# Which engine makes the low parts of the weight slabs in the wide blocks: GpSimd every third, or VectorE all

## The chip, the cores and the metric

One Trainium2 chip, 8 cores, each working on its own 128 of the 1024 rows. A time is the device time of the slowest core in microseconds (us). TensorE, VectorE, ScalarE, GpSimd and SyncE appear in profile rows as PE (PEld for its weight loads), DVE, ACT, POOL and SP; a q behind a name means that engine's queue.

## The reference

One layer with two groups of heads over a shared input projection, everything in float32:

```python
proj = x @ w_in + b_in
qa, ka, va, ga, qb, kb, vb, gb, qi, ki, wi = split(proj)
ya = chunk_relpos_attention(qa, ka, va, rel_bias)        # 8 heads, a band of 9 chunks of 64
qb, kb, qi, ki = rope(...)
yb = indexed_sparse_attention(qb, kb, vb, qi, ki, wi, 256)
y = concat([ya * silu(ga), yb * silu(gb)]) @ w_out
ple = sigmoid(x @ w_pg + b_pg) * (p @ w_ple)
out = layer_norm(2 ** 0.25 * x + y + ple, ln_g, ln_b)
```

The sparse group scores keys with an indexer: `score = sum_h w_idx[h] * relu(q_idx[h] . k_idx / 8)` over 8 indexer heads; each query attends its 256 best keys.

## The kernel before

Each core holds x transposed (its own 128 rows and the rows it attends to) and streams all weights. A float32 product is made of three products of a high and a low part: high is a rounded copy (float32r), low is the rest. So a weight slab, 128 x 1024 elements, 512 KB, goes through four hands: SyncE fetches it into `raw` (5 buffers, `slab`, L531 to L554); ScalarE rounds it into `slab_hi` (`split_hi`, L828); VectorE (`split_lo`, L977) or GpSimd (L603) subtracts and writes `slab_lo`; TensorE multiplies (`product3`, L642). `slab_hi` and `slab_lo` have 4 buffers each. SyncE fetches slab n when the low part of slab n - 5 is made (`wait_lo`, L552), in order of n; ScalarE rounds slab n when TensorE is through with slab n - 4.

Slabs 0 to 31 are x and the first weights. From slab 32 on blocks follow in the order of `BLOCKS`. Key and value blocks (K0, V0, ... K7, V7: one head each) have 2 slabs and 8 steps of TensorE, a quarter of a slab each. Wide blocks have 8 slabs and one step for each slab: QI0 (slabs 36 to 43), QA0 (44 to 51), GA0 (52 to 59), later GA1 (68 to 75), QA1 (80 to 87), PG0 (92 to 99), GB0 (105 to 112), QB0 (117 to 124). PLE0 has one slab, 100. From `LATE_SLAB` = 129 (block QB1) on, `raw` has 11 buffers and VectorE makes every low part.

All engines walk through one list, `SCHEDULE`, written by hand in `make_schedule`. Each walks in its own queue, in order, and takes the steps that are its own. At each step of TensorE ("mm") a slab further ahead is split first: on ScalarE, VectorE and GpSimd, the loop `while done < lead(step)` splits slab m + 3 ahead of the stages that follow the step of slab m. `pool_splits(n)` says whose slab n is; `POOL_DONE`, `wait_lo` and the loops of VectorE and GpSimd read it. Before, GpSimd makes the low parts of all key and value slabs before slab 129 (32 of them) and of each wide slab with n % 3 = 2 (21).

The stages around slabs 36 to 63:

- after slab 43: evacuation of QI0 (VectorE, L1056: bank plus bias) and its rotation (L515 to L520, six operations on VectorE, each waiting for an earlier one)
- after slab 47: QI0's transpose (TensorE, L731), rounded by ScalarE (L834), low parts by VectorE (L983, two halves)
- "dots" 0 to 7, one for each indexer head, after slabs 49, 51, 53, 55, 57, 59 and two steps of K1 (slabs 60 and 61): four products of TensorE (L772, L773), Relu on ScalarE in place (L867), and `score += w * relu` on VectorE (L1150). TensorE's products for dots h wait for the sum of dots h - 1
- after slab 51 QA0's evacuation, after slab 55 its transpose, after slab 59 GA0's evacuation

In each value block from V1 on, the evacuation (L1215, L1216), the last low part of the probabilities (L983, `prob_t`) and TensorE's transpose of the value rows (L731) stand at its end, behind the split of slab m + 3, m being the block's last slab. VectorE also picks the 256 best keys in the key and value blocks (L1162, L1157). GpSimd's queue also issues the fetches of bias rows (L571) at the fourth slab of each biased block, and of the position bias (L576), and rotates the QB blocks.

Of the kernel before, what the change touches and what calls it, by code (L numbers as in the profile page):

```python
# [81 lines left out]
def kind(block):  # L82
    return block.rstrip("0123456789")
# [151 lines left out]
def pool_splits(n):  # L235

    if n < FIRST_ITEMS:
        return False
    if n >= LATE_SLAB:
        return False  # L240
    b = max((b for b in BLOCKS if FIRST_SLAB[b] <= n), key=FIRST_SLAB.get)
    return kind(b) in "KV" or n % 3 == 2


POOL_DONE = np.cumsum([pool_splits(n) for n in range(N_SLABS)]).tolist()


# [51 lines left out]
def build_program(nc, shapes):  # L299
# [96 lines left out]
    def wait_lo(eng, n):  # L396

        if pool_splits(n):
            eng.wait_ge(pool_lo_ok, POOL_DONE[n])
        else:  # L400
            eng.wait_ge(lo_ok, n + 1 - POOL_DONE[n])
# [129 lines left out]
    with es, nc.Block() as block:  # L531
# [33 lines left out]
        def _(pool):  # L565
# [32 lines left out]
            for step in SCHEDULE:  # L598
                while done < lead(step):
                    if pool_splits(done):  # L600
                        pool.wait_ge(hi_ok, done + 1)
                        for at, h, l in item_parts(done):
                            nc.gpsimd.tensor_tensor(l, raw_of(done)[:, at], f(h), ALU.subtract).then_inc(pool_lo_ok, 1)  # L603
                    done += 1
# [728 lines left out]
```

## Time and profile before

| what | value |
|---|---|
| median of 3 runs | 595.0 us (594.81 to 595.55) |
| the profiled execution | 594.82 us |
| its span, slowest core (core 5) | 593.0 us |
| spans of all cores | 581.0 to 593.0 us |
| busy: TensorE, VectorE, ScalarE, GpSimd | 559.4, 420.5, 276.9, 164.7 us |
| GpSimd low parts (L603) | 53, 130.0 us |

Rows give start and duration in us, engine, line, operation, output and inputs by name, shapes, the count, and in brackets the engine's idle time before it and what ended it. Rows of core 5 unless a group says otherwise.

### The profile page before, as it was taken

To read this page: it belongs to the slowest core of one execution; us is meant where nothing else is said; L and a number is where in the kernel's file an instruction comes from. 1 tells how busy PE (TensorE), PEld (TensorE's weight loads), DVE (VectorE), ACT (ScalarE), POOL (GpSimd) and SP (SyncE) were. 2 spreads that over 40 slices of the span, in tenths; PEclk is the share of its full clock that TensorE was granted. 3 is DMA by queue.
4 is the path that set the end of the run, shared out by engine and by line. 5 is a ranking of instruction groups with operands and counts; after the bars stand their busy time and mean duration, and the time that the engine had idled before them with its cause. 6 is when DMAs were issued, how large, how long until landed. Compare 5 with 4: busy or idle time off the path is not lost.

```text
span 593.0 us, 8513 instructions; the slowest of 8 cores (581.0 to 593.0 us)
## 1 busy us (share of the span) xinstructions
PE 559.4 (94%) x3292; PEld 511.2 (86%) x3292; DVE 420.5 (71%) x599; ACT 276.9 (47%) x393; POOL 164.7 (28%) x103
## 2 busy tenths in 40 slices
PE   5999899879899999999999999999989999999991
PEld 4999899667799998999989999989978788888881
DVE  3685662687443674875776876977459989999996
ACT  4555222656632234344244244153247677677770
POOL 2000711534631317318117127038302300100002
PEclk9999899989999999999999999999989999999997
DMA  7768663877522218429329328337149998999911
GB/s 198 217 180 253 216 206 102 259 238 224 164 73 72 81 40 254 159 72 272 110 75 297 118 80 271 103 125 247 63 140 309 312 360 275 265 329 324 311 72 71
DMA packets 32440, 111.74 MB, mean 188 GB/s; under 512 B 3872, under 2 KB 6064, under 8 KB 32016
## 3 DMA queue, kind: packets, MB, share of 16 engines
q1 hardware_dynamic: 30096, 102.32, 54.1%
q0 software_dynamic: 2304, 8.88, 5.2%
q8 instruction: 26, 0.43, 0.3%
q14 instruction: 14, 0.11, 0.1%
HBM read 110.13 MB, written 1.05 MB: 187 GB/s over the span
## 4 chain that ended last, share of the span: by engine, by line
PE 80%; DVE 11%; issue 3%; DMA 2%; ACT 2%; POOL 0%; SPq 0%; DVEq 0%; ACTq 0%
PE banks L642 72%; DVE slab_lo L977 5%; PE banks L731 3%; PE banks L808 3%; ACT slab_hi L828 1%; DMA raw<-in_w_slabs 1%; DMA raw<-in_x_t 1%; PE banks L809 1%; DVE prob_t L983 1%; DVE score L1150 1%; DVE row L1265 1%; PE banks L772 1%; DVE row L1253 1%; DVE stats L1051 0%; PE banks L773 0%
## 5 line engine op out<-in xcount | busy, mean ns | idle before, releaser
L603 POOL TENSOR_TENSOR slab_lo<-raw,slab_hi 128x1024 fp32r<-128x1024 f32 x53 | 130.0, 2463 | 260.6 <-ACT slab_hi L828 260.5
L828 ACT CAST slab_hi<-raw 128x1024 fp32r<-128x1024 f32 (+2 forms) x163 | 151.7, 944 | 88.2 <-PE banks L642 49.2
L977 DVE TENSOR_TENSOR slab_lo<-raw,slab_hi 128x1024 fp32r<-128x1024 f32 (+2 forms) x110 | 128.3, 1179 | 29.2 <-ACT slab_hi L828 18.5
L642 PE MATMUL banks<-slab_hi,x_hi 128*128 128x512 f32 (+2 forms) x352 | 137.7, 391 | 8.8 <-DVE slab_lo L977 4.9
L642 PE MATMUL banks<-slab_hi,x_lo 128*128 128x512 f32 (+2 forms) x352 | 133.1, 378 | 0.0
L642 PE MATMUL banks<-slab_lo,x_hi 128*128 128x512 f32 (+2 forms) x352 | 132.8, 377 | 0.0
L642 PE MATMUL banks<-x_hi,slab_hi 128*128 128x384 f32 (+1 forms) x512 | 121.4, 313 | 1.8 <-DVE masks_band L1011 1.8
L642 PE MATMUL banks<-x_lo,slab_hi 128*128 128x384 f32 (+1 forms) x512 | 119.9, 310 | 0.0
L642 PE MATMUL banks<-x_hi,slab_lo 128*128 128x384 f32 (+1 forms) x512 | 119.8, 310 | 0.0
L642 PEld LDWEIGHTS banks<-slab_hi,x_hi 128*128 128x128 f32 x352 | 67.3, 191 | 22.3 <-DVE slab_lo L977 6.9
L642 PEld LDWEIGHTS banks<-x_hi,slab_hi 128*128 128x128 f32 x512 | 80.4, 189 | 2.6 <-issue 2.0
L642 PEld LDWEIGHTS banks<-x_lo,slab_hi 128*128 128x128 f32 x512 | 79.8, 189 | 0.0
L642 PEld LDWEIGHTS banks<-x_hi,slab_lo 128*128 128x128 f32 x512 | 79.8, 189 | 0.0
L642 PEld LDWEIGHTS banks<-slab_hi,x_lo 128*128 128x128 f32 x352 | 67.5, 192 | 11.8
L642 PEld LDWEIGHTS banks<-slab_lo,x_hi 128*128 128x128 f32 x352 | 67.7, 192 | 9.3
L977 DVE TENSOR_TENSOR slab_lo<-x_home,slab_hi 128x1024 fp32r<-128x1024 f32 x40 | 48.3, 1218 | 5.8 <-ACT slab_hi L828 5.7
L834 ACT CAST prob_t<-banks 128x512 fp32r<-128x512 f32 (+1 forms) x34 | 17.4, 512 | 68.9 <-PE banks L731 68.9
L828 ACT CAST slab_hi<-x_home 128x1024 fp32r<-128x1024 f32 x40 | 41.7, 1052 | 10.8 <-PE banks L642 10.8
L983 DVE TENSOR_TENSOR prob_t<-banks,prob_t 128x512 fp32r<-128x512 f32 (+1 forms) x34 | 20.1, 591 | 29.7 <-ACT prob_t L834 29.6
L1162 DVE MAX8 best<-score 128x8 f32<-128x1024 f32 x32 | 39.2, 1224 | 2.2 <-DVE block_row L1056 0.6
L1157 DVE MATCH_REPLACE8 score<-best,score 128x1024 f32<-128x1024 f32 x32 | 38.7, 1208 | 0.0
L919 ACT ACTIVATE y_prob<-banks,low 128x640 f32<-128x640 f32 (+1 forms) x16 | 15.3, 958 | 34.0 <-DVE low L1084 34.0
(179 smaller groups left out, 583.5 us busy)
## 6 DMA issues: line engine op xcount, KB each, us to landing
raw<-in_w_slabs SPq DMA_DIRECT2D x132, 512.0 KB, 5.5
x_home<-in_w_slabs SPq DMA_DIRECT2D x40, 512.0 KB, 7.7
raw<-in_x_t SPq DMA_DIRECT2D x15, 512.0 KB, 4.8
bias_row<-in_b_rows POOLq DMA_DIRECT2D x13, 256.0 KB, 6.8
raw<-in_w_first SPq DMA_DIRECT2D x16, 164.0 KB, 3.8
row<-in_x_own POOLq DMA_DIRECT2D x1, 1024.0 KB, 10.4
toeplitz<-in_toep POOLq DMA_DIRECT2D x8, 128.0 KB, 4.1
kv_b<-in_ln_g POOLq DMA_DIRECT2D x1, 1024.0 KB, 12.7
```

The source lines that it names most:

```text
L603: nc.gpsimd.tensor_tensor(l, raw_of(done)[:, at], f(h), ALU.subtract).then_inc(pool_lo_ok, 1)
L642: last = nc.tensor.matmul(o, ll if p == 2 else lh, rl if p == 1 else rh, start=first and p == 0 and opens, stop=final and p == 2 and closes)
L731: last = nc.tensor.transpose(o, t, i)
L772: nc.tensor.matmul(s_ps[:, at], qi[odd][:, t, :], ki_hi[:, at], start=True, stop=False)
L808: nc.tensor.matmul(two(pv_ps[:, 0:2 * P]), vh, pt[:, i, :, :], start=i == 0, stop=False)
L828: last = nc.scalar.copy(h, raw_of(n)[:, at])
L834: last = nc.scalar.copy(dst, src)
L919: nc.scalar.activation(prob_of(h)[:, 0:tiles_of(h) * P], s_ps[:, score_cols(h)], ACT.Exp, bias=low[:], scale=-1.0, accum_out=total[:]).the ...
L977: last = nc.vector.tensor_tensor(l, raw_of(n)[:, at], f(h), ALU.subtract)
L983: last = nc.vector.tensor_tensor(dst, src, f(h), ALU.subtract)
L1157: nc.vector.match_replace(out=score[:], in_to_replace=best[:], in_values=score[:], imm_value=TAKEN).then_inc(picked, 1)
L1162: nc.vector.max(best[:], score[:]).then_inc(picked, 1)
```

## The change

GpSimd splits only slabs of key and value blocks; VectorE makes the low part of every slab of the wide blocks. The slabs that change hands are 38, 41, 44, 47, 50, 53, 56, 59 (QI0 to GA0), 68, 71, 74 (GA1), 80, 83, 86 (QA1), 92, 95, 98 (PG0), 107, 110 (GB0) and 119, 122 (QB0): 21.

```diff
@@ pool_splits(n) @@
     if n >= LATE_SLAB:
         return False
     b = max((b for b in BLOCKS if FIRST_SLAB[b] <= n), key=FIRST_SLAB.get)
-    return kind(b) in "KV" or n % 3 == 2
+    return kind(b) in "KV"
```

## Rows read from the trace of the kernel before

**Rows 1.** The page: busy us, share of the span, instructions.
```profile
PE 559.4 (94%) x3292; PEld 511.2 (86%) x3292; DVE 420.5 (71%) x599; ACT 276.9 (47%) x393; POOL 164.7 (28%) x103
```

**Rows 2.** The page: the chain that ended last, by engine and by line.
```profile
PE 80%; DVE 11%; issue 3%; DMA 2%; ACT 2%; POOL 0%; SPq 0%; DVEq 0%; ACTq 0%
PE banks L642 72%; DVE slab_lo L977 5%; PE banks L731 3%; PE banks L808 3%; ACT slab_hi L828 1%; DMA raw<-in_w_slabs 1%; DMA raw<-in_x_t 1%; PE banks L809 1%; DVE prob_t L983 1%; DVE score L1150 1%; DVE row L1265 1%; PE banks L772 1%; DVE row L1253 1%; DVE stats L1051 0%; PE banks L773 0%
```

**Rows 3.** Stretches: busy us and instructions; last PEclk, DMA share, GB/s.
```profile
110.00:120.00 10.00, 7.76 (x31) 5.21 (x30) 7.18 (x8) 5.30 (x6) 3.89 (x2) 1.00 0.99 304
125.00:130.00 5.00, 5.00 (x17) 3.94 (x16) 3.83 (x5) 1.46 (x2) 0.00 (x0) 0.68 0.89 273
152.00:440.00 288.00, 284.02 (x1816) 270.40 (x1815) 190.41 (x268) 105.54 (x149) 109.51 (x58) 1.00 0.43 136
466.00:555.00 89.00, 88.96 (x471) 74.86 (x471) 81.84 (x119) 63.34 (x89) 2.67 (x5) 1.00 0.95 309
```
The busy columns are in the order PE, PEld, DVE, ACT, POOL.

**Rows 4.** Spans and mean granted clock of three cores.
```profile
core 4: 588.6 us, clock 0.990
core 5: 593.0 us, clock 0.985
...
core 7: 581.0 us, clock 0.993
```

**Rows 5.** Core 5, timeline: V0's and QI0's evacuation; dots 0, 5, 7.
```profile
100.78 0.62 DVE L1215 TENSOR_SCALAR y_prob<-banks,bias_cols 128x384 f32<-128x384 f32 x1 [10.65 <-PE banks L642]
115.92 0.68 DVE L1056 TENSOR_TENSOR block_row<-banks,bias_row 128x512 f32<-128x512 f32 x1
129.58 1.01 ACT L867 ACTIVATE banks<-banks 128x1024 f32<-128x1024 f32 x1 [2.15 <-PE banks L773]
151.43 1.01 ACT L867 ACTIVATE banks<-banks 128x1024 f32<-128x1024 f32 x1 [0.43 <-PE banks L773]
160.28 1.01 ACT L867 ACTIVATE banks<-banks 128x1024 f32<-128x1024 f32 x1 [0.54 <-PE banks L773]
```

**Rows 6.** Core 4, timeline: QI0's evacuation; dots 0 and 7.
```profile
116.17 0.68 DVE L1056 TENSOR_TENSOR block_row<-banks,bias_row 128x512 f32<-128x512 f32 x1
126.47 1.01 ACT L867 ACTIVATE banks<-banks 128x1024 f32<-128x1024 f32 x1 [0.69 <-PE banks L773]
156.94 1.01 ACT L867 ACTIVATE banks<-banks 128x1024 f32<-128x1024 f32 x1 [0.56 <-PE banks L773]
```

**Rows 7.** Core 7, timeline: dots 0 and 7.
```profile
120.94 1.01 ACT L867 ACTIVATE banks<-banks 128x1024 f32<-128x1024 f32 x1 [0.80 <-PE banks L773]
149.27 1.01 ACT L867 ACTIVATE banks<-banks 128x1024 f32<-128x1024 f32 x1 [0.55 <-PE banks L773]
```

**Rows 8.** VectorE: an undisturbed low part (page); one rotation operation (timeline).
```profile
L977 DVE TENSOR_TENSOR slab_lo<-x_home,slab_hi 128x1024 fp32r<-128x1024 f32 x40 | 48.3, 1218 | 5.8 <-ACT slab_hi L828 5.7
118.64 0.41 DVE L516 TENSOR_TENSOR block_row<-block_row,own_tab 128x256 f32<-128x256 f32 x1
```

**Rows 9.** TensorE, timeline: the first product of slabs 47 and 48.
```profile
118.49 0.50 PE L642 MATMUL banks<-slab_hi,x_hi 128*128 128x512 f32 x1 [0.78 <-POOL slab_lo L603]
...
124.01 0.50 PE L642 MATMUL banks<-slab_hi,x_hi 128*128 128x512 f32 x1 [2.65 <-DVE slab_lo L977]
```

**Rows 10.** GpSimd and VectorE side by side, timeline: two pairs.
```profile
120.53 2.34 POOL L603 TENSOR_TENSOR slab_lo<-raw,slab_hi 128x1024 fp32r<-128x1024 f32 x1 [2.10 <-ACT slab_hi L828]
120.56 3.39 DVE L977 TENSOR_TENSOR slab_lo<-raw,slab_hi 128x1024 fp32r<-128x1024 f32 x1
...
147.99 2.38 POOL L603 TENSOR_TENSOR slab_lo<-raw,slab_hi 128x1024 fp32r<-128x1024 f32 x1 [0.71 <-ACT slab_hi L828]
148.85 1.28 DVE L1150 SCALAR_TENSOR_TENSOR score<-banks,w_idx,score 128x1024 f32<-128x1024 f32 x1 [3.58 <-ACT banks L867]
```

**Rows 11.** Slab 46: SyncE's issue of the fetch, ScalarE's rounding.
```profile
107.06 0.33 SPq L552 DMA_DIRECT2D raw<-in_w_slabs  x1
...
113.69 1.05 ACT L828 CAST slab_hi<-raw 128x1024 fp32r<-128x1024 f32 x1 [3.18 <-DMA raw<-in_w_slabs]
```

**Rows 12.** GA1: TensorE's transpose behind V2 (timeline), two slabs (chain).
```profile
221.82 0.41 PE L731 MATMUL banks<-ident,y_prob 128*128 128x128 f32 x2 [0.33 <-DVE prob_t L983]
...
222.45 2.75 PE banks L642 x12
```

## The prediction

> **What bounds the kernel now.** I read the busy line first: TensorE is busy 94% of the span, VectorE 71%, GpSimd 28% [rows 1]. The chain that ended last is 80% TensorE and 11% VectorE; of the rest, "DVE slab_lo" (VectorE's low parts) is the largest piece with 5% [rows 2]. So only what makes TensorE wait can move the time, and VectorE is the engine that does it most. Next, where. A table by stretches shows TensorE busy for 284.0 of 288 us between 152 and 440 us and for 88.96 of 89 between 466 and 555, but only 7.8 of 10 us between 110 and 120, and its clock granted at 0.68 of full speed, between its two levels of 1.2 and 2.4 GHz, in 125 to 130, right behind a wait that ended at 124.0 [rows 3, 9]. The losses that can be had lie in the blocks QI0, QA0 and GA0 (slabs 36 to 59), some 100 to 151 us.
>
> The cores agree. Cores 5, 4 and 7 end at 593.0, 588.6 and 581.0 us [rows 4], and start the last of ScalarE's eight passes over the indexer's products ("dots") at 160.28, 156.94 and 149.27 [rows 5 to 7]. From there to the end they take 432.7, 431.7 and 431.7 us. The slowest core is therefore made before dots 7, and what that stretch gives is given to the end.
>
> I split the stretch on core 5 by three marks [rows 5]: A, up to E, the start of VectorE's evacuation of QI0 (115.92); B, from E to the pass of dots 0 (129.58), 13.7 us; C, from dots 0 to dots 7 (160.28), 30.7 us. On core 4 E is 116.17, B 10.3 and C 30.5 [rows 6]; on core 7 C is 28.3 [rows 7].
>
> **The cost of a split.** The change takes 21 of GpSimd's 53 low parts and gives them to VectorE: 8 in QI0 to GA0, 13 in GA1, QA1, PG0, GB0 and QB0. One takes GpSimd 2.34 to 2.4 us and VectorE, undisturbed, 1.22 [rows 8, 10]. But they disturb each other: VectorE's low part of slab 48 began at 120.56, beside a GpSimd one of 120.53 to 122.87, and took 3.39 us, so that it ended 1.08 us after GpSimd's. An operation with one input in PSUM, dots' sum at 148.85, took its usual 1.28 beside another GpSimd split [rows 10]. So a split on GpSimd holds up a VectorE subtraction from SBUF for as long as it runs. The Trainium skill ("SBUF — State Buffer", Who interferes with whom) states this as an exclusive lock on a shared port pair, held for the whole instruction; with that rule alone GpSimd's splits would cost VectorE up to their whole 2.4 us and the move of all 21 could only relieve it. The sum does not go that far: it follows the queue.
>
> **A, up to E.** SyncE fetches slab 46 when the low part of slab 41 is made. GpSimd made it; the fetch went out at 107.06, and ScalarE began on slab 46 at 113.69, after 3.18 us of waiting for it [rows 11]. GpSimd's split takes 2.4 us and so began at some 104.6; VectorE, idle then, ends it at 105.8. The fetch leaves 1.2 us sooner. Slab 46 stands ahead of the evacuation in VectorE's queue, so E moves with it, unless the transfers are limited by the memory: the DMA engines' share in 110 to 120 is 0.99 [rows 3]. Bounds: 0 and -1.2. I take -1.0, since the wait sits at the start of that stretch.
>
> **B, from E to dots 0.** TensorE waited 0.78 us for GpSimd's low part of slab 47 and 2.65 for VectorE's of slab 48 [rows 9], which stood behind the rotation of QI0 and the lock. After the change VectorE does it all, in this order: evacuation 0.68, six operations of the rotation at 0.41, low parts 47 to 50 at 1.22, two low parts of the transposed QI0 at 0.68 (the same width as the evacuation): 0.68 + 2.46 + 4.88 + 1.36 = 9.4 us [rows 5, 8, 10]. Then TensorE's four products for dots 0, at 2.75/12 = 0.23 each [rows 12]: B = 10.3. Slab 47 is worse off: it is ready at E + 4.4, where TensorE reached it at E + 1.4, a new wait of 3 us behind the rotation; slab 48 follows 1.2 us later instead of after two locks. Core 5 gains 3.4; core 4, whose B was 10.3 already, nothing. If the clock's fall stayed without the lock, some 1.6 us (5 us at 0.32 less) would stay of core 5's gain.
>
> **C, dots 0 to dots 7.** For each of dots 1 to 5 TensorE works two slabs and four products, 2.75 + 0.92 = 3.67 us [rows 12]; VectorE two low parts and one sum, 2.44 + 1.28 = 3.72 [rows 8, 10]. They are level: VectorE becomes the pace, by 0.05. On top come QA0's evacuation 0.68, the low part of its transpose 0.68, and one lock: slab 60 is GpSimd's still, and the low part of 59 meets it, 0 to 2.4 us, I take 1.2. Five times 3.72 and these are 21.2 us. Dots 5 to 7 lie in block K1, where nothing changes: 160.28 - 151.43 = 8.85 [rows 5]. C = 30.0: core 5 gains 0.7, core 4 0.5.
>
> So the last pass starts on core 5 at 160.3 - 1.0 - 3.4 - 0.7 = 155.2, on core 4 at 156.9 - 1.0 - 0.5 = 155.4. With their distances to the end, 587.9 and 587.1: 5.1 us less for the slowest.
>
> **The later wide blocks.** Thirteen splits are 15.9 us more on a VectorE busy 190 of 288 us [rows 3], and it gets back what locks took there. In GA1, QA1 and PG0 a low part already stands ahead of the value block's evacuation, and TensorE waits 0.33 us each time [rows 12]. In GB0 and QB0 that slab (107, 119) was GpSimd's; now these two get the wait as well: +0.7 in all (bounds 0 and 2 x 1.22). That VectorE keeps up otherwise is shown from 466 to 555 us, where it makes every low part, with the later heads' softmax between, and TensorE has no gap [rows 3].
>
> At nothing I cost: slab 38, in VectorE's idle time before 100 us (10.65 us, the idle ahead of its first row in [rows 5]); the bias rows that GpSimd fetches, which go out sooner; SyncE's queue, which waits for the same slabs in the same order. Were VectorE's idle time gone, slab 38 would cost its 1.22.
>
> **The sum.** -5.1 + 0.7 = -4.4. The profiled execution took 594.8 us, 1.8 more than its span of 593.0, so it would take 590.4; the median of the three runs, 595.0, lies 0.2 us above it: **590.6 us**. A measurement of this kernel can tell about 0.2%, 1.2 us.
>
> **Rivals.** *Memory sets the stretch.* Fetches leave sooner, and land when they did. For it: the share of 0.99 [rows 3]. Then A and C give nothing, core 5 keeps B's 3.4, and its span is 593.0 - 3.4 + 0.7 = 590.3, the time 1.8 more, 592.1, and 593.7 if the clock's 1.6 us stay. Chance of about 592.5: 0.17.
>
> *More is given back.* Without locks all cores run C at core 7's 28.3 us, 1.7 less than the 30.0 of the sum, since VectorE's operations overlap a little and slabs 59 and 60 do not meet: 590.6 - 1.7 = 588.9. Against it: 3.72 is VectorE's own pace. Chance 0.12.
>
> *VectorE's queue becomes the bound (slower).* Place: dots 1 to 5. TensorE's next dots needs the last sum, and the sum stands in VectorE's queue behind low parts that wait for ScalarE, which waits for the transfer. If each of the five sums is one low part late (1.22, less the 0.2 to 0.3 us by which TensorE comes later anyway), C grows by 4.7 on every core. Core 5 keeps B's 3.4 and no more: a span of 593.0 - 3.4 + 4.7 + 0.7 = 595.0, a time of 596.8. It decides when low parts reach VectorE over 1.2 us late. For it: 2.44 + 1.28 exceeds TensorE's 3.67; on core 4 B has nothing to give. The Trainium skill ("Perfetto Trace Analysis", Optimizing Scalar/DVE Operations) says that when VectorE is saturated, moving work from it to other engines, GpSimd even, may make sense; this change does the opposite, and by that rule alone it would lose. In the stretch VectorE is close to saturated, but part of its busy time is the hold-up by GpSimd [rows 10]. Chance 0.15.
>
> *Nothing.* Gains on core 5 and losses behind the rotation cancel: 595. Chance 0.07. That the change doesn't do what it says I leave out: the one rule is read by all queues and counters.
>
> **Chances.** Forecast 0.49, its own range 589 to 592 (A's bounds, the lock of slab 60, the two waits). Faster 0.49 + 0.17 + 0.12 = 0.78, same 0.07, slower 0.15. The range from 587.0 to 597.0 leaves out the far part of the slower case and the tail of the larger gain, together under 0.2.
>
> **What would show it.** VectorE's low parts at 1.22 between 104 and 140; B near 10.3 on all cores, with one TensorE wait of about 3 us at slab 47; waits of 0.33 us at five value blocks in place of three; the cores' ends closer together; GpSimd with 32 splits. Wrong: TensorE waits for sums at each dots (the slower rival), or ScalarE's waits for slab 46 unmoved (memory), or losses of TensorE between 152 and 440.

## The result, and the profile after

The changed kernel takes 593.0 us where the kernel before takes 594.9 on the same chips (medians of 20 executions each): ratio 0.9967, 95% interval 0.9953 to 0.998, or 2.0 us less. Timed again beside the experiments it gave 0.9966 (0.9947 to 0.9985). Faster, as forecast, but by less than half of the 4.4 us. The medians of before differ from batch to batch (593.1 to 594.9), so each kernel below is compared with the runs of before of its own batch. Some executions fall into a slow state, with one die's cores some per cent longer at a lower clock; ratios, intervals and the last columns of the table below leave them out, and no profiled execution is one.

The page of the changed kernel, slowest core, answers to [rows 1, 2]:

```profile
PE 557.5 (94%) x3292; PEld 509.2 (86%) x3292; DVE 423.3 (72%) x620; ACT 277.3 (47%) x393; POOL 111.5 (19%) x82
...
PE 69%; DVE 14%; DMA 7%; issue 4%; ACT 3%; POOL 1%; SPq 0%; DVEq 0%; ACTq 0%
...
L603 POOL TENSOR_TENSOR slab_lo<-raw,slab_hi 128x1024 fp32r<-128x1024 f32 x32 | 77.5, 2445 | 254.6 <-ACT slab_hi L828 254.6
```

GpSimd has its 32 splits and 53 us less work; VectorE has 21 instructions more and only 2.8 us more busy time. The chain that ended last has another shape: the DMA has 7% of it where it had 2% [rows 2], and VectorE 14% where it had 11%. Spans of the cores, where before they ran from 581.0 to 593.0 [rows 4]:

```profile
core 0: 587.0 us, clock 0.987
core 1: 588.5 us, clock 0.987
core 2: 586.2 us, clock 0.987
core 3: 591.1 us, clock 0.988
core 4: 588.4 us, clock 0.986
core 5: 589.5 us, clock 0.986
core 6: 586.5 us, clock 0.990
core 7: 588.4 us, clock 0.993
```

That the ends lie closer together is a matter of these two executions: in the timed ones the slowest core lies 3.3 us above the mean of the cores before, and 3.2 and 2.8 in the changed kernel's two batches.

**The hold-up went.** Groups of VectorE's instructions between 100 and 150 us, first of the kernel before (core 5), then of the changed kernel (core 3); after the bar busy us and mean ns of one:

```profile
L977 DVE TENSOR_TENSOR slab_lo<-raw,slab_hi 128x1024 fp32r<-128x1024 f32 x14 | 23.5, 1701 | 6.0 <-ACT slab_hi L828 5.6
```

```profile
L977 DVE TENSOR_TENSOR slab_lo<-raw,slab_hi 128x1024 fp32r<-128x1024 f32 x21 | 25.2, 1222 | 3.6 <-ACT slab_hi L828 2.6
```

Seven low parts more cost VectorE 1.7 us (25.2 - 23.5), because the mean of one fell from 1.70 to 1.22 us.

**Core 3 went by the forecast, cores 4 and 7 did not.** The timeline of core 3 with the marks of [rows 5], and TensorE's waits there:

```profile
115.98 0.68 DVE L1056 TENSOR_TENSOR block_row<-banks,bias_row 128x512 f32<-128x512 f32 x1
120.24 0.50 PE L642 MATMUL banks<-slab_hi,x_hi 128*128 128x512 f32 x1 [2.47 <-DVE slab_lo L977]
126.36 1.01 ACT L867 ACTIVATE banks<-banks 128x1024 f32<-128x1024 f32 x1
157.03 1.01 ACT L867 ACTIVATE banks<-banks 128x1024 f32<-128x1024 f32 x1 [0.54 <-PE banks L773]
```

From E to dots 0, B, is 126.36 - 115.98 = 10.4 us, with one wait at slab 47, where the prediction put it. It is the only core of this execution near 10.3. The same part on core 7:

```profile
114.66 0.68 DVE L1056 TENSOR_TENSOR block_row<-banks,bias_row 128x512 f32<-128x512 f32 x1
117.52 1.05 ACT L828 CAST slab_hi<-raw 128x1024 fp32r<-128x1024 f32 x1 [4.04 <-DMA raw<-in_w_slabs]
119.88 0.50 PE L642 MATMUL banks<-slab_hi,x_hi 128*128 128x512 f32 x1 [2.71 <-DVE slab_lo L977]
122.45 1.05 ACT L828 CAST slab_hi<-raw 128x1024 fp32r<-128x1024 f32 x1 [1.36 <-DMA raw<-in_w_slabs]
123.54 1.23 DVE L977 TENSOR_TENSOR slab_lo<-raw,slab_hi 128x1024 fp32r<-128x1024 f32 x1 [1.19 <-ACT slab_hi L828]
124.79 0.68 DVE L983 TENSOR_TENSOR v_hi<-banks,v_hi 64x512 fp32r<-64x512 f32 x1
126.24 0.50 PE L772 MATMUL banks<-prob_t,v_hi 128*128 128x512 f32 x1 [1.52 <-DVE v_lo L983]
127.47 1.01 ACT L867 ACTIVATE banks<-banks 128x1024 f32<-128x1024 f32 x1 [0.88 <-PE banks L773]
```

ScalarE waits 4.04 us for the transfer of slab 47, then 1.36 for that of slab 50. VectorE's low part of slab 50, which GpSimd made before, now stands in VectorE's queue ahead of the low parts of QI0's transpose, sits idle for 1.19 us, and TensorE waits for those at dots 0: B is 12.8. On core 4 it is 13.2.

**The later blocks as forecast.** TensorE's transposes behind V5 and V6, core 5; the three other value blocks show what they showed in [rows 12]:

```profile
348.60 0.63 PE L731 MATMUL banks<-ident,y_prob 128*128 128x128 f32 x4 [0.28 <-DVE prob_t L983]
...
391.60 0.63 PE L731 MATMUL banks<-ident,y_prob 128*128 128x128 f32 x4 [0.33 <-DVE prob_t L983]
```

Stretches of core 3 (columns as in [rows 3]):

```profile
110.00:120.00 10.00, 7.35 (x30) 5.10 (x28) 7.27 (x11) 5.24 (x5) 0.54 (x1) 1.00 1.01 294
...
152.00:440.00 288.00, 283.39 (x1804) 269.37 (x1803) 192.96 (x280) 106.40 (x150) 72.70 (x43) 0.99 0.44 136
```

TensorE loses 0.6 us more between 152 and 440 than before, and between 110 and 120 the DMA engines' share is 1.01, as full as before (0.99).

**One table for all.** The parts of the stretch, each a mean over the eight cores of one profiled execution, read from the same marks: from V0's evacuation to E (A), E to dots 0 (B), dots 0 to 5, dots 5 to 7, and dots 7 to the end (D). The last columns are from the timed executions, kernel minus before of the same batch: mean of all cores' spans, and of the slowest core's (standard error of such a difference 0.2 to 0.3 for the mean, 0.3 to 0.6 for the slowest).

```
kernel                     A      B   d0-5  d5-7      D | mean   slowest
before                  13.8   11.3   21.4   8.5  432.3 |
changed                 13.0   12.0   20.3   8.8  433.3 |
e5 changed again        12.6   11.4   20.1   8.7  432.9 | -1.5   -2.0
e1 early blocks only    13.0   11.5   20.1   8.8  433.0 | -2.0   -2.6
e2 later blocks only    13.8   11.5   21.9   8.7  434.0 | +1.1   +1.0
e3 107, 119 back        12.8   11.5   19.8   8.9  433.8 | -0.9   -0.2
e4 47, 50 back          12.9   11.6   20.7   8.8  433.5 | -1.0   -0.9
e6 useless splits       15.0   13.9   22.5   8.9  433.6 | +5.4   +3.6
e7 changed, half fetch  11.7   10.3   19.4   8.9  433.2 | -4.4   -6.1
e8 before, half fetch   12.9   13.3   20.7   8.9  432.8 | +0.5   -1.1
e12 changed, six halved 12.0   10.5   19.8   8.8  433.5 | -3.6   -3.6
e9 third slab           13.1   11.1   19.9   8.7  432.0 | -3.5   -4.2
e11 third slab again    12.8   11.6   20.1   8.7  431.7 | -3.1   -4.0
e10 turn sooner         12.5   11.3   19.9   8.9  431.6 | -3.3   -3.9
```

A single execution is a draw, but several of these kernels are the same up to a point, and their rows can be averaged. Up to slab 63, before and e2 are alike, and so are changed, e5, e1, e3, e9 and e11: over the two and over the six, A falls from 13.8 to 12.9, B stays (11.4 and 11.5), dots 0 to 7 fall from 30.3 to 28.8. In the later blocks, D is 432.7 over before, e1 and e8, and 433.4 over the seven with all 13 later splits on VectorE (changed, e5, e2, e4, e6, e7, e12).

### The profile page after: what moved, and what is told of

Its sections match the earlier page's. It is cut to its first block, busy times and chain, and to the rows that moved or that the text cites. A ratio compares the mean times of both kernels' runs of the same rounds, so it can differ in the third digit from the quotient of the medians.

```text
span 591.1 us, 8513 instructions; the slowest of 8 cores (586.2 to 591.1 us)
## 1 busy us (share of the span) xinstructions
PE 557.5 (94%) x3292; PEld 509.2 (86%) x3292; DVE 423.3 (72%) x620; ACT 277.3 (47%) x393; POOL 111.5 (19%) x82
## 4 chain that ended last, share of the span: by engine, by line
PE 69%; DVE 14%; DMA 7%; issue 4%; ACT 3%; POOL 1%; SPq 0%; DVEq 0%; ACTq 0%
PE banks L642 62%; DVE slab_lo L977 6%; PE banks L731 3%; DMA raw<-in_w_slabs 3%; DMA raw<-in_x_t 3%; PE banks L808 2%; DMA bias_row<-in_b_rows 2%; ACT slab_hi L828 1%; DVE prob_t L983 1%; PE banks L809 1%; DVE banks L1084 1%; ACT prob_t L834 1%; DVE y_prob L1215 1%; DVE x_lo L977 1%; PE banks L772 1%
## 5 line engine op out<-in xcount | busy, mean ns | idle before, releaser
L977 DVE TENSOR_TENSOR slab_lo<-raw,slab_hi 128x1024 fp32r<-128x1024 f32 (+2 forms) x131 | 136.5, 1059 | 31.4 <-ACT slab_hi L828 20.0
L603 POOL TENSOR_TENSOR slab_lo<-raw,slab_hi 128x1024 fp32r<-128x1024 f32 x32 | 77.5, 2445 | 254.6 <-ACT slab_hi L828 254.6
L642 PEld LDWEIGHTS banks<-slab_hi,x_lo 128*128 128x128 f32 x352 | 67.0, 190 | 11.5
## 6 DMA issues: line engine op xcount, KB each, us to landing
kv_b<-in_ln_g POOLq DMA_DIRECT2D x1, 1024.0 KB, 11.7
```

The costliest lines, as they stand in the source:

```text
L642: last = nc.tensor.matmul(o, ll if p == 2 else lh, rl if p == 1 else rh, start=first and p == 0 and opens, stop=final and p == 2 and closes)
L977: last = nc.vector.tensor_tensor(l, raw_of(n)[:, at], f(h), ALU.subtract)
```

## The experiments

The theory after the result: GpSimd's splits do hold VectorE up as costed, but in the changed kernel late transfers of slabs 46 to 51 take their place ahead of dots 0. The rivals: VectorE's queue itself is the bound; or the later blocks give back more than 0.7 us. A third, that TensorE's clock falls behind the waits, had no run of its own; the traces of these runs show its part, and it is told behind them.

**The two halves.** In `pool_splits`, one of the two added lines for each run:

```diff
-    return kind(b) in "KV"
+    return kind(b) in "KV" or (n % 3 == 2 and n >= FIRST_SLAB["K1"])   # e1_early
+    return kind(b) in "KV" or (n % 3 == 2 and n < FIRST_SLAB["K1"])    # e2_late
```

> VectorE takes over only the 8 splits of QI0, QA0 and GA0; the 13 later ones stay with GpSimd. Theory (the later blocks cost what the prediction said, +0.7 us, and from the cores' distances between dots 7 and the end perhaps 1.0): 0.7 to 1.0 us below the changed kernel, ratio to before 0.995, and TensorE waits 0.33 us for prob_t at three value blocks, not five. Rival (the later blocks are free and the whole loss against the forecast lies before dots 7): the same as the changed kernel, 0.9967.

> The other half alone: VectorE takes over only the 13 splits from GA1 to QB0. Theory: slower than before by 0.7 to 1.0 us, ratio 1.0015, with two more waits at V5 and V6. Rival (free): 1.000. Rival (locks were costly there too, relief): below 1.000.

e1 gave 0.9961 (0.9944 to 0.9977), e2 1.0022 (1.0006 to 1.0037). The later blocks alone cost 1.0 us, the early ones alone gain 2.6, and the sum of the two, -1.6 (on the mean of the cores -0.9), is within the spread of the changed kernel's -2.0 (-1.5). The intervals of e1 and the changed kernel overlap; on the mean of the cores they are at -2.0 and -1.5. The later blocks do not relieve VectorE in any way that reaches the end.

**Slabs 107 and 119 back to GpSimd.**

```diff
-    return kind(b) in "KV"
+    return kind(b) in "KV" or n in (107, 119)
```

> The changed kernel with slabs 107 and 119 alone given back to GpSimd. Theory (their low part stands ahead of the value block's evacuation in VectorE's queue and makes TensorE wait): the whole 0.7 to 1.0 us of the later blocks comes back, ratio to before 0.995, waits at V5 and V6 gone. Rival (the cost is spread over all 13): as the changed kernel, 0.9967.

Measured: 1.0000 (0.9983 to 1.0017), and 0.9 us less than before on the mean of the cores. Neither. The two waits behind V5 and V6 are gone, and at the first slab of the next key block another stands in their place (TensorE, core 2):

```profile
356.83 0.56 PE L642 MATMUL banks<-x_hi,slab_hi 128*128 128x384 f32 x2 [0.95 <-POOL slab_lo L603]
...
400.44 0.57 PE L642 MATMUL banks<-x_hi,slab_hi 128*128 128x384 f32 x2 [0.88 <-POOL slab_lo L603]
```

Slabs 113 and 125 come late from GpSimd, by more than the 0.33 us that was saved. At slab 113 of this core ScalarE, which rounds ahead of GpSimd, had itself waited 2.16 us for the transfer; why it comes later than before was not traced further.

**Slabs 47 and 50 back to GpSimd.**

```diff
-    return kind(b) in "KV"
+    return kind(b) in "KV" or n in (47, 50)
```

> The changed kernel with slabs 47 and 50 alone given back to GpSimd. Theory (the forecast's 4.4 us were missed because slab 47 stands behind the rotation and slab 50, when its transfer is late, stands ahead of the low parts on which dots 0 waits): from QI0's evacuation to dots 0 about 10 to 11 us on all cores in place of 10.4 to 13.2, 1 to 2 us below the changed kernel, ratio 0.994. Rival (the hold-up by GpSimd costs as much as the queue: rotation and slab 48 meet it): 11 to 12 us for that part, no better than the changed kernel, 0.997 to 1.000.

Measured: 0.9989 (0.9974 to 1.0003), B 11.6. The rival's number: what the queue no longer costs, the hold-up costs again. Added up over the timelines between E and dots 0, what VectorE's low parts take above 1.22 us and its rotation operations above 0.41 is 3.3 us on the mean of the cores here, 3.2 in the kernel before and nothing in the changed kernel.

**The changed kernel again.**

> The changed kernel itself, beside the same runs of before as the three below. All theories: 0.9967 within the spread of the slowest core, 0.995 to 0.9985, and the mean of all cores lower by no more than 1 us.

0.9966 (0.9947 to 0.9985). The slowest core as expected; the mean of the cores lies 1.5 us below before where 1 was given as the most.

**The hold-up alone.** GpSimd makes eight subtractions for nobody, at the old places; VectorE keeps all its own. The main part of the edit (left out: the declarations of `idle_ok` and `idle`, and a wait for all eight in VectorE's queue long after):

```diff
+                    elif done % 3 == 2 and FIRST_SLAB["QI0"] < done < FIRST_SLAB["K1"]:
+                        pool.wait_ge(hi_ok, done + 1)
+                        pool.wait_ge(kb_roped, 1)
+                        pool.wait_ge(idle_ok, idle)
+                        nc.gpsimd.tensor_tensor(y_f, kb, vb, ALU.subtract).then_inc(idle_ok, 1)
+                        idle += 1
```

> The changed kernel, in which GpSimd also makes eight useless subtractions of the same size, at the places of its former splits 38 to 59; nothing waits for their results, and their result is not used. Theory (a GpSimd subtraction holds up VectorE's for as long as it runs, and this was the larger part of what the early half gave back): VectorE's low parts of 2 to 3.4 us come back, E to dots 0 and dots 0 to 5 each 1 to 2 us longer, 2 to 4 us above the changed kernel. Rival (the hold-up was hidden; the gain came from low parts that were ready sooner, 1.2 instead of 2.4 us): within 0.7 us of the changed kernel.

Measured: 1.0062 (1.0036 to 1.0087); the mean of the cores is 5.4 us above before and 6.9 above the changed kernel, more than expected. VectorE's low parts in 100 to 150 us on core 3, as above:

```profile
L984 DVE TENSOR_TENSOR slab_lo<-raw,slab_hi 128x1024 fp32r<-128x1024 f32 x21 | 35.3, 1722 | 0.6
```

10 us of busy time for the same 21 instructions, from eight GpSimd instructions on which no one waits. The waits ran both ways; GpSimd's took up to 3.45 us (line 609 is the useless one):

```profile
103.45 1.23 DVE L984 TENSOR_TENSOR slab_lo<-raw,slab_hi 128x1024 fp32r<-128x1024 f32 x1
103.49 3.45 POOL L609 TENSOR_TENSOR y_prob<-kv_b 128x1024 f32<-128x1024 f32 x1 [6.33 <-ACT slab_hi L835]
```

It started 0.04 us after a VectorE split and ended 2.3 us behind it. The Trainium skill ("SBUF — State Buffer", Who interferes with whom) calls this an exclusive lock, and says that the order of issue decides who blocks. The trace agrees: 2.3 us is about what the subtraction takes alone.

**Transfers halved.** In the fetch of SyncE, first in the changed kernel (e7), then in the kernel before (e8), then for six slabs of the changed kernel (e12). These kernels leave the right halves of those slabs out, so their outputs are not the reference's:

```diff
                     src, w = io["w_slabs"][n - FIRST_ITEMS], SLAB
+                    if 44 <= n < 64:            # e7, e8; e12: 46 <= n < 52
+                        src, w = src[:, 0:SLAB // 2], SLAB // 2
```

> The changed kernel, fetching only the left half of the slabs 44 to 63 (256 KB in place of 512; the right halves are what the buffer held, so the projections of QA0, GA0, K1 and V1 are not the reference's). Theory (late transfers of slabs 46 to 50 keep E and dots 0 above VectorE's own pace): ScalarE's waits for the transfer go, E comes 12 us or less behind V0's evacuation, E to dots 0 is 10.3 on all cores, 2 to 3.5 us below the changed kernel. Rival (VectorE's queue is the bound): E to dots 0 stays 11 to 12, less than 1 us below.

Measured: 0.9894 (0.9867 to 0.9921), slowest core 4.1 us below the changed kernel, mean 3.0 below. Core 0:

```profile
101.78 0.62 DVE L1217 TENSOR_SCALAR y_prob<-banks,bias_cols 128x384 f32<-128x384 f32 x1 [4.75 <-PE banks L644]
113.52 0.68 DVE L1058 TENSOR_TENSOR block_row<-banks,bias_row 128x512 f32<-128x512 f32 x1
123.85 1.01 ACT L869 ACTIVATE banks<-banks 128x1024 f32<-128x1024 f32 x1 [0.73 <-PE banks L775]
143.21 1.01 ACT L869 ACTIVATE banks<-banks 128x1024 f32<-128x1024 f32 x1 [0.74 <-PE banks L775]
```

A is 11.74, B 10.33 and dots 0 to 5 19.36 us, and all eight cores have these to 0.03. B is the 10.3 of the prediction's sum. From dots 0 to dots 5 TensorE, the first busy column, is busy for 19.05 of the 19.36 us and VectorE, the third, for 16.66:

```profile
123.85:143.21 19.36, 19.05 (x86) 15.21 (x85) 16.66 (x15) 15.04 (x16) 4.79 (x3) 1.00 0.60 163
```

> The kernel before, with the halved fetches of slabs 44 to 63 as in e7 (the projections of QA0, GA0, K1 and V1 are not the reference's). It shows what the change is worth where no transfer is late. Theory (GpSimd's splits hold VectorE up in the kernel before, and late transfers hide most of what their removal gives): E to dots 0 about 12, dots 0 to 5 about 21, 3.5 to 5 us above e7, ratio to before 0.997. Rival (the hold-up matters only where transfers are late): within 1.5 us of e7, 0.992.

Measured: 0.9981 (0.9955 to 1.0006). Core 1:

```profile
99.33 0.62 DVE L1217 TENSOR_SCALAR y_prob<-banks,bias_cols 128x384 f32<-128x384 f32 x1 [10.65 <-PE banks L644]
112.20 0.68 DVE L1058 TENSOR_TENSOR block_row<-banks,bias_row 128x512 f32<-128x512 f32 x1
125.52 1.01 ACT L869 ACTIVATE banks<-banks 128x1024 f32<-128x1024 f32 x1 [1.37 <-PE banks L775]
146.03 1.01 ACT L869 ACTIVATE banks<-banks 128x1024 f32<-128x1024 f32 x1 [0.73 <-PE banks L775]
```

With its fetches halved the kernel before needs 13.3 us for B, against 11.3 with whole ones, and gains nothing on the mean of the cores. Between e8 and e7 lie 4.9 us on the mean of the cores and 5.0 on the slowest: that is what the change is worth with these fetches, and near what the prediction had summed (-4.4). B gives 3.0 of it.

> The changed kernel, fetching only the left half of the six slabs 46 to 51 (their right halves are what the buffer held, so part of QA0's projection is not the reference's). Theory (these six transfers, all under way at once, are what keeps the changed kernel above VectorE's own pace between V0's evacuation and dots 0): A 11.7 and B 10.3 on all cores, dots 0 to 5 as in the changed kernel, near 20; mean of the cores 2 to 2.5 us below the changed kernel, ratio to before 0.992. Rival (the memory's load by all cores over the whole stretch matters, not these six): A and B fall by less than half of that, ratio 0.995.

Measured: 0.9935 (0.9912 to 0.9958), mean of the cores 2.1 us below the changed kernel (-3.6 against -1.5). B is 10.3 on seven cores of eight, 11.6 on one (core 5); dots 0 to 5 stay at 19.8, and A keeps 0.3 us above e7, as slab 45, not one of the six, is still waited for (0.75 us on the mean). Whole, the six transfers of half a megabyte cost the stretch 2 us.

**The clock, from the same traces.** The core of e12 with the longer B, core 5 (columns as in [rows 3], and TensorE's wait for slab 47), and then core 7, whose B is 10.3:

```profile
115.00:120.00 5.00, 3.00 (x11) 2.00 (x10) 4.93 (x8) 1.79 (x2) 0.21 (x1) 0.87 0.54 141
117.96 0.50 PE L644 MATMUL banks<-slab_hi,x_hi 128*128 128x512 f32 x1 [2.00 <-DVE slab_lo L979]
120.00:125.00 5.00, 5.00 (x21) 4.17 (x20) 3.91 (x6) 3.16 (x4) 0.00 (x0) 0.79 0.85 267
```

```profile
116.38 0.50 PE L644 MATMUL banks<-slab_hi,x_hi 128*128 128x512 f32 x1 [1.14 <-DVE slab_lo L979]
120.00:125.00 5.00, 5.00 (x23) 3.70 (x21) 4.92 (x6) 3.79 (x5) 0.00 (x0) 1.00 0.96 294
```

Slab 47 is ready 4.3 us behind E on both cores; TensorE only waits longer for it on core 5. Behind that wait its granted clock fell from the upper level, 2.4 GHz, to the lower, 1.2 GHz, for a while: 1.7 us lost in all (5 x 0.13 + 5 x 0.21). B came out 1.3 us longer. In B such a fall is on none of e7's cores, on 20 of the 48 of the six executions with this early half (their B is 11.9, the others' 11.2), on 2 of the 16 of before and e2 (13.9 against 11.1), one of them the core 5 of [rows 3], and on all eight of e8, core 1 for one:

```profile
118.95 0.66 PE L733 MATMUL banks<-ident,block_row 128*128 128x128 f32 x4 [2.69 <-DVE block_row L520]
120.00:125.00 5.00, 4.92 (x15) 3.94 (x16) 4.58 (x6) 2.90 (x4) 0.00 (x0) 0.67 0.72 145
```

So e8's B is long for its clock, and hardly for more hold-up (3.6 us, before 3.2). A fall costs 1.3 us where nothing else differs (e12); how much of the difference elsewhere is the clock and how much the wait ahead of it was not separated by a run.

**A better split of the work.** The 0.33 us waits come from the third slab of a block standing in VectorE's queue. So GpSimd gets that slab and the sixth in the later wide blocks, and nothing in the early ones:

```diff
-    return kind(b) in "KV"
+    i = n - FIRST_SLAB[b]
+    return kind(b) in "KV" or (i % 3 == 2 and n >= FIRST_SLAB["K1"])
```

> The kernel that leaves the blocks before K1 to VectorE, as e1, and gives GpSimd in the later wide blocks the third and sixth slab of each (70, 73, 82, 85, 94, 97, 107, 110, 119, 122). Theory (TensorE's 0.33 us waits behind value blocks come from a low part of the slab of index 2 ahead of the evacuation in VectorE's queue): none of the five waits, 0.6 to 1.0 us below e1, ratio to before 0.9945. Rival (as in e3 the wait only moves to GpSimd's low part of the next key block's first slab): as e1, 0.996.

> e9 again, beside e10 and the same runs of before. Theory: 0.992 to 0.994 and no wait of TensorE behind the value blocks. If 0.9922 was luck of the slowest core it comes back to e1's 0.996.

Measured: 0.9922 (0.9895 to 0.9949) and again 0.9923 (0.9893 to 0.9952): 589.1 and 589.2 us. Against e1 that is 1.6 and 1.4 us less on the slowest core, 1.5 and 1.1 on the mean, where 0.6 to 1.0 was expected. The waits at the transposes are gone. From the list of who waited for whom (total us, times, longest), slowest core of the changed kernel:

```profile
PE banks L731 <- DVE prob_t L983: 1.6, 5, 0.3
```

The list of e9 has no such line; of GpSimd's low parts it has:

```profile
PE banks L643 <- POOL slab_lo L604: 0.9, 2, 0.6
```

**Dots 0 out from behind slab 50**, on top of e9:

```diff
-                stages.append((start["V7"] + 5 if b == "QB0" else end[b] + (7 if b == "QB1" else 4), ("block_turn", b)))
+                stages.append((start["V7"] + 5 if b == "QB0" else end[b] + {"QB1": 7, "QI0": 3}.get(b, 4), ("block_turn", b)))
```

> e9 with QI0's transpose one slab earlier, after slab 46 in place of 47, so that VectorE makes the low parts on which dots 0 waits ahead of slab 50's and TensorE transposes in its wait for slab 47. Theory (slab 50's late transfer in VectorE's queue sets dots 0): E to dots 0 from 10.3..12 to 9.4 to 10.5, 0.7 to 1.2 us below e9, ratio to before 0.9905. Rival (dots 0 sooner only makes the next slabs wait for their transfers): as e9.

Measured: 0.9931 (0.9901 to 0.996); B 11.3, between e9's two 11.1 and 11.6. The rival holds: slab 50's place in the queue is what the timeline of core 7 showed, but it is not what sets B; with it out of the way B is as long. ScalarE still waits for the transfers of slabs 47, 48 and 49, on the mean of the cores 0.8, 0.6 and 0.9 us; which of them takes over was not traced.

## Why the prediction was right and wrong

- *What bounds the kernel, and where*: right. The gain arises between slab 36 and dots 7, and 0.7 us of loss behind it.
- *The price of a split* (1.22 against 2.4 us, and the hold-up): right, shown by e6 and by low parts of 1.22 us in place of 1.70.
- *A, -1.0*: right in size: 13.8 to 13.0 and 12.6 on the mean. The way was the one given: ScalarE's wait for slab 46 fell from 2.0 to 0.6 us on the mean of the cores (that for slab 45 rose from 0.6 to 1.2 and 0.7). The bound of -1.2 was passed only with the fetches halved (11.7), and there the kernel before falls too (12.9).
- *B*: **the step that failed**. "Core 5 gains 3.4" took B = 9.4 + 0.9 = 10.3 for all cores after, and core 5's 13.7 for the slowest core before. The sum of VectorE's work is exact (e7: 10.3 on every core). But it presumes that every slab is there when its turn comes, and the rows already showed a DMA share of 0.99 [rows 3] and 3.18 us of waiting for one slab [rows 11]. And the 3.4 us had no mate on the other cores, where B had been 9.9 to 12.4. On the mean B went nowhere: 11.3 before, 12.0 and 11.4 after, over all like executions 11.4 and 11.5.
- *Where B's gain went*: VectorE got its 3.2 us of hold-up back, but took 2.4 for slabs 47 and 50, and sits idle between E and dots 0 for 1.8 and 1.2 us where it did for 0.3. With the fetches halved that idle time is gone (e7 and e12: 0.2 and 0.3). Part of it is the transfers themselves, part the fall of TensorE's clock behind the wait at slab 47, on 4 and 3 cores of eight where it had been on one. The prediction held 1.6 us for the clock, but only as an "if" and for core 5; it happened, and on more cores.
- *Why core 5 misled*: on the four cores whose B was near 10 the hold-up in B was 2.2 to 2.8 us, on the other four 3.9 to 4.4, and of these core 5 alone had the clock's fall as well (13.7 against 11.9 to 12.4). Halved fetches put all eight cores of the kernel before near that state (e8, B 13.3), and that is why e8 and e7 lie as far apart as the prediction's sum: it was right for a core like core 5, and most cores were not like it. The memory rival (0.17, 592.1 us) came nearest in time, but had the parts the wrong way round: A and C gave what it denied them, and B, whose 3.4 us it kept, gave nothing.
- *C, -0.7*: mis-sized the other way. On the mean dots 0 to 7 fell from 29.9 to 29.1 and 28.8; over all like executions by 1.5, to the 28.8 that is near the 28.3 of the rival "more is given back". VectorE's pace of 3.72 was not the bound; TensorE's was: in e7 dots 0 to 5 took 19.4 for the 21.2 of the sum, with TensorE busy for 19.05. The lock of slabs 59 and 60 put in at 1.2 us did not occur: no low part between dots 0 and dots 7 takes longer than alone.
- *The later blocks, +0.7*: the five waits of 0.33 us came as forecast. By time it was +1.0 (e2), by D +0.7.
- *The slower rival* (VectorE's queue as the bound): did not come; e7 has more of that queue than e8 and is 4.9 us faster. The rule of the Trainium skill ("Perfetto Trace Analysis", Optimizing Scalar/DVE Operations) against the change goes on to say that, because the two engines share a port, moving work between them might not help. Here it had not: the seven splits of this stretch that GpSimd made saved VectorE 1.7 us, of the 8.5 that making them takes.
- *The sum*: -0.9 (A), +0.1 (B), -1.5 (C), +0.7 (later) give -1.6 on the mean of the cores; the timed executions give -1.5, and -2.0 on the slowest. A single execution's slowest core is a draw, and core 5's 593.0 was one; the prediction corrected it as if it were a fixed loss.

## What to carry to other kernels

Before an engine's share of elementwise work is moved, add to its price what it does to the engine it shares a port with: here eight subtractions on GpSimd cost VectorE as much as making them itself. Then ask what arrives just behind the stall that goes, and check it on every core: here the gain that only the slowest core's trace showed, in a stretch where the DMA's share is 1, was mostly that core's luck with its transfers and its clock. Read the granted clock behind every wait that a change makes, moves or joins. And it matters which slab of a block is handed over: two rules with 10 and 13 later slabs for GpSimd differ by 1.1 to 1.5 us of a 589 us kernel, and the one with fewer is faster.

## What was not expected of the hardware

- The kernel before, with 20 of its transfers halved, was no faster on the mean of the cores (+0.5 us). With them whole, TensorE waited in pieces, none above 1.7 us in B on the seven cores that kept their clock; with them halved, it waited 2.6 to 2.7 us at once on every core, and the clock fell on all eight.
- With the fetches halved all eight cores agree within 0.03 us over dots 0 to 5 (e7), while the same code with whole ones spreads over 2.8 us in B alone (10.4 to 13.2).
- The hold-up works both ways and can last for several operations: a GpSimd subtraction of 2.4 us took 3.45 beside VectorE's, and two VectorE low parts in a row took 6.54 us beside two of GpSimd's.
